# Expert matrices loaded by four transfers of 1 MB and released by quarters, in place of two halves

### What does this kernel compute?

```python
logits = (x @ w_router + b_router).astype(jnp.float32)
top_val, top_idx = lax.top_k(logits, TOP_K)          # 4 of 32
gate = jax.nn.softmax(top_val, axis=-1)
...
def expert_block(args):
    xe, e = args
    gt = jnp.minimum(xe @ w_gate[e] + b_gate[e], SWIGLU_LIMIT)
    up = jnp.clip(xe @ w_up[e] + b_up[e], -SWIGLU_LIMIT, SWIGLU_LIMIT)
    h = gt * jax.nn.sigmoid(SWIGLU_ALPHA * gt) * (up + 1.0)
    return h @ w_down[e] + b_down[e]
```

### What does the change do?

Each matrix is loaded by four transfers of 1 MB, two rows (8 KB) a partition. TensorE waits for a quarter ahead of every second chunk, and adds to one count per matrix kind (`gate_read`, `up_read`, `down_read`) after every second chunk; SyncE waits on that count for each quarter. The counts start at 3, so that quarter h of the last block `used` of an expert is free at 4 `used` + h. `down_done` goes, and ScalarE, which copies the block's result, waits on `down_read` instead; `gate_done` and `up_done` stay for VectorE.

```diff
--- before.py
+++ after.py
@@ -230,13 +230,12 @@
 
             eng.wait_ge(sem("tables_done"), 1)
 
-        def load_halves(eng, buf, src, name, used=None, count=None):
-
-            step = src.shape[1] // 2
-            for h in range(2):
+        def load_quarters(eng, buf, src, name, used=None, count=None):
+
+            for h in range(4):
                 if used is not None:
-                    eng.wait_ge(sem(used[h]), count)
-                eng.dma_start(buf[:, 4 * h:4 * h + 4, :], src[:, step * h:step * h + step, :]).then_inc(sem(f"{name}_{h}"), 16)
+                    eng.wait_ge(sem(used), count * 4 + h)
+                eng.dma_start(buf[:, 2 * h:2 * h + 2, :], src[:, 2 * h:2 * h + 2, :]).then_inc(sem(f"{name}_{h}"), 16)
 
         def weights(v, e):
             return v[bass.ds(e, 1)].rearrange("a p c n -> p (a c) n")
@@ -314,7 +313,7 @@
                 group(s, w_att_v[:, :, s, :], "pw_mm", 4 * (s + 1))
 
             sp.wait_ge(sem("p_mm"), PAIRS)
-            load_halves(sp, WG[0], wg_v[0], "wg0")
+            load_quarters(sp, WG[0], wg_v[0], "wg0")
             sp.wait_ge(sem("o_mm"), PAIRS)
             sp.wait_ge(sem("bias_ready"), 1)
             sp.dma_start(ln1g_bc, ln1_g.broadcast_to([P, D])).then_inc(sem("ln1_in"), 16)
@@ -331,25 +330,25 @@
             sp.dma_start(nkp_v, ktok[:, 0:2, :]).then_inc(sem("k_out"), 16)
             sp.dma_start(nks_v[PAST - NS_:PAST], ktok[0:NS_, 2, :]).then_inc(sem("k_out"), 16)
             sp.wait_ge(sem("ktok_mm"), 6)
-            load_halves(sp, WU[0], wu_v[0], "wu0")
+            load_quarters(sp, WU[0], wu_v[0], "wu0")
             sp.wait_ge(sem("mix_ready"), KC)
-            load_halves(sp, WD[0], wd_v[0], "wd0")
+            load_quarters(sp, WD[0], wd_v[0], "wd0")
             sp.wait_ge(sem("out_mm"), 3)
-            load_halves(sp, WG[1], wg_v[1], "wg1")
+            load_quarters(sp, WG[1], wg_v[1], "wg1")
             sp.wait_ge(sem("k_out"), 32)
-            load_halves(sp, WU[1], wu_v[1], "wu1")
+            load_quarters(sp, WU[1], wu_v[1], "wu1")
             sp.wait_ge(sem("v_out"), 32)
             sp.wait_ge(sem("logit_mm"), 2)
-            load_halves(sp, WD[1], wd_v[1], "wd1")
+            load_quarters(sp, WD[1], wd_v[1], "wd1")
             sp.wait_ge(sem("tables_done"), 1)
 
             with sp.Fori(1, E // 2) as q:
                 for par in range(2):
                     used = sp.value_load(tbl[0:1, bass.ds(q * 2 + (par - 1), 1)], min_val=1, max_val=200)
                     e = sp.value_load(order[0:1, bass.ds(q * 2 + par, 1)], min_val=0, max_val=E - 1)
-                    load_halves(sp, WG[par], weights(wg_v, e), f"wg{par}", ["gate_half", "gate_done"], used)
-                    load_halves(sp, WU[par], weights(wu_v, e), f"wu{par}", ["up_half", "up_done"], used)
-                    load_halves(sp, WD[par], weights(wd_v, e), f"wd{par}", ["down_half", "down_done"], used)
+                    load_quarters(sp, WG[par], weights(wg_v, e), f"wg{par}", "gate_read", used)
+                    load_quarters(sp, WU[par], weights(wu_v, e), f"wu{par}", "up_read", used)
+                    load_quarters(sp, WD[par], weights(wd_v, e), f"wd{par}", "down_read", used)
 
             used = sp.value_load(tbl[0:1, E - 1:E], min_val=1, max_val=200)
             sp.wait_ge(sem("gate_done"), used)
@@ -386,6 +385,8 @@
 
             pool.sem_inc(sem("proj_evac"), 4)
             pool.sem_inc(sem("yadd"), 3)
+            for name in ("gate_read", "up_read", "down_read"):
+                pool.sem_inc(sem(name), 3)
             for name in ("gsig", "h_ready", "y_sb", "hT_ready", "bc_mm", "gath_mm", "sel_ready"):
                 pool.sem_inc(sem(name), 1)
             link(pool.memset(ident, 0.0))
@@ -609,7 +610,7 @@
                 act.wait_ge(sem("gmin"), i + 1)
                 act.wait_ge(sem("h_ready"), i + 1)
                 act.activation(tin, PS[:, 0, 0:256], ACT.Sigmoid, scale=SW_ALPHA).then_inc(sem("sig"), 1)
-                act.wait_ge(sem("down_done"), i + 1)
+                act.wait_ge(sem("down_read"), i * 4 + 7)
                 act.copy(ysb, PS[:, 2, 256:512]).then_inc(sem("y_sb"), 1)
 
 
@@ -1318,18 +1319,18 @@
                                         start=(tt == 0), stop=(tt == 2))
                 ins.then_inc(sem("gath_mm"), 1)
 
-            def gate_or_up(bank, buf, loaded, count, which, half, done, hot_count=None):
+            def gate_or_up(bank, buf, loaded, count, which, read, done, hot_count=None):
 
                 for c in range(KC):
-                    if c % 4 == 0:
-                        pe.wait_ge(sem(f"{loaded}_{c // 4}"), count)
+                    if c % 2 == 0:
+                        pe.wait_ge(sem(f"{loaded}_{c // 2}"), count)
                     if c == 4 and hot_count is not None:
                         pe.wait_ge(sem("hot_ready"), hot_count)
                     for q in range(Q):
                         ins = pe.matmul(PS[32 * q:32 * q + 32, bank, 0:256], xg[:, c, :],
                                         buf[:, c, 256 * q:256 * q + 256], start=(c == 0), stop=False)
-                    if c == KC // 2 - 1:
-                        ins.then_inc(sem(half), 1)
+                    if c % 2 == 1:
+                        ins.then_inc(sem(read), 1)
                 for q in range(Q):
                     ins = pe.matmul(PS[32 * q:32 * q + 32, bank, 0:256], hot[:, 0:1].broadcast_to([96, SLOTS]), bias[which][:, q, :],
                                     start=False, stop=True)
@@ -1361,12 +1362,12 @@
                         pe.wait_ge(sem("xg_ready"), i + 1)
                         pe.wait_ge(sem("gsig"), i + 1)
                         pe.wait_ge(sem("scat_ready"), i + 1)
-                        gate_or_up(0, WG[par], f"wg{par}", q * 16 + 16, 0, "gate_half", "gate_done", i * 2 + 2)
+                        gate_or_up(0, WG[par], f"wg{par}", q * 16 + 16, 0, "gate_read", "gate_done", i * 2 + 2)
                         pe.wait_ge(sem("y_sb"), i + 1)
                         pe.wait_ge(sem("yadd"), i * 3 + 3)
                         combine(i, 0)
                         pe.wait_ge(sem("hT_ready"), i + 1)
-                        gate_or_up(1, WU[par], f"wu{par}", q * 16 + 16, 1, "up_half", "up_done")
+                        gate_or_up(1, WU[par], f"wu{par}", q * 16 + 16, 1, "up_read", "up_done")
                         pe.wait_ge(sem("yadd"), i * 3 + 4)
                         combine(i, 1)
                         pe.wait_ge(sem("sel_ready"), i + 3)
@@ -1379,14 +1380,13 @@
 
                         pe.wait_ge(sem("hT_ready"), i + 2)
                         for ck in range(KC):
-                            if ck % 4 == 0:
-                                pe.wait_ge(sem(f"wd{par}_{ck // 4}"), q * 16 + 16)
+                            if ck % 2 == 0:
+                                pe.wait_ge(sem(f"wd{par}_{ck // 2}"), q * 16 + 16)
                             for n in range(Q):
                                 ins = pe.matmul(PS[32 * n:32 * n + 32, 2, 256:512], hT[:, ck, :],
                                                 WD[par][:, ck, 256 * n:256 * n + 256], start=(ck == 0), stop=(ck == KC - 1))
-                            if ck == KC // 2 - 1:
-                                ins.then_inc(sem("down_half"), 1)
-                        ins.then_inc(sem("down_done"), 1)
+                            if ck % 2 == 1:
+                                ins.then_inc(sem("down_read"), 1)
 
             total = pe.value_load(tbl[0:1, E:E + 1], min_val=1, max_val=200)
             pe.wait_ge(sem("y_sb"), total + 1)
```

### Where does the old version spend its time?

One profiled execution on the slowest core, in us unless ns is written; L12 is line 12 of the kernel. 1 busy time (PEld: TensorE's weight loads), 2 busy tenths in 40 slices (PEclk: granted clock), 3 DMA queues, 4 the chain that ended last, 5 costly groups with the idle time before them and its releaser, 6 DMA issues.

```text
span 1409.5 us, 40780 instructions
## 1 busy us (share of the span) xinstructions
PE 1278.7 (91%) x16754; PEld 729.6 (52%) x16755; DVE 614.3 (44%) x1156; ACT 206.6 (15%) x386; POOL 135.1 (10%) x337
## 2 busy tenths in 40 slices
PE   8999999999988899999989989898897988769994
PEld 5777675576644455545545545454453544335552
DVE  0369994452165243433434334333333333223445
ACT  1111112342111111111111111111010110101111
POOL 2900000000001011001000100100010100001010
PEclk9999999999989999999999999999998999889997
DMA  8333234515679990698998998999999999999996
GB/s 282 115 129 128 86 131 149 187 60 217 240 329 427 428 414 0 268 430 374 413 428 358 430 430 358 429 428 429 430 426 430 428 428 431 426 430 428 428 431 233
DMA packets 57170, 459.68 MB, mean 326 GB/s; under 512 B 5426, under 2 KB 9250, under 8 KB 32539
## 3 DMA queue, kind: packets, MB, share of 16 engines
q1 hardware_dynamic: 56858, 459.03, 78.9%
q10 hardware_dynamic: 289, 0.33, 0.1%
HBM read 455.14 MB, written 4.73 MB: 326 GB/s over the span
## 4 chain that ended last, share of the span: by engine, by line
PE 63%; DMA 32%; DVE 2%; ACT 1%; issue 1%; SPq 0%; another core or an unknown queue 0%; POOLq 0%; POOL 0%; ACTq 0%; DVEq 0%
DMA SB<-in_w_down_dram 27%; PE PS L1329 17%; PE PS L1045 12%; PE PS L1385 10%; PE PS L1317 4%; DMA SB<-in_w_up_dram 4%; PE PS L1344 3%; PE PS L1215 2%; PE PS L1156 2%; PE PS L1111 2%; PE PS L1235 2%; PE PS L1064 1%; PE PS L1071 1%; PE PS L1346 1%; PE PS L1026 1%
## 5 line engine op out<-in xcount | busy, mean ns | idle before, releaser
L1329 PE MATMUL PS<-SB 128*32 128x256 f32 x7424 | 449.4, 394 | 72.8 <-DMA SB<-in_w_up_dram 34.5
L1329 PEld LDWEIGHTS PS<-SB 128*32 128x32 f32 x7424 | 240.9, 113 | 262.9 <-issue 76.2
L1385 PE MATMUL PS<-SB 128*32 128x256 f32 x3712 | 215.6, 381 | 20.2 <-DMA SB<-in_w_down_dram 20.0
L935 DVE SCALAR_TENSOR_TENSOR SB<-PS,SB 128x1024 f32<-128x1024 f32 x176 | 193.7, 1100 | 8.6 <-PE PS L1344 4.0
L945 DVE TENSOR_SCALAR PS<-PS 128x256 f32<-128x256 f32 x58 | 25.1, 432 | 386.3 <-PE PS L1334 386.3
L1045 PE MATMUL PS<-SB 128*128 128x320 f32 x640 | 172.7, 432 | 0.0
L1385 PEld LDWEIGHTS PS<-SB 128*32 128x32 f32 x3712 | 113.3, 110 | 104.7 <-DMA SB<-in_w_down_dram 28.2
L1045 PEld LDWEIGHTS PS<-SB 128*128 128x128 f32 x640 | 121.4, 190 | 50.4
L674 DVE SCALAR_TENSOR_TENSOR SB<-SB 128x350 f32<-128x350 f32 x240 | 118.5, 577 | 0.0
L613 ACT COPY SB<-PS 128x256 f32<-128x256 f32 x58 | 21.6, 372 | 652.8 <-PE PS L1385 652.8
L1317 PE MATMUL PS<-SB 128*32 128x256 f32 (+1 forms) x1416 | 98.2, 391 | 0.0
(11 more groups left out here) (220 smaller groups left out, 891.0 us busy)
## 6 DMA issues: line engine op xcount, KB each, us to landing
SB<-in_w_gate_dram SPq DMA_DIRECT2D x64, 2048.0 KB, 30.3
SB<-in_w_up_dram SPq DMA_DIRECT2D x64, 2048.0 KB, 35.9
SB<-in_w_down_dram SPq DMA_DIRECT2D x64, 2048.0 KB, 39.2
SB<-in_w_in_dram SPq DMA_DIRECT2D x13, 2048.0 KB, 7.7
SB<-in_w_pw_dram SPq DMA_DIRECT2D x2, 2048.0 KB, 9.8
SB<-in_w_att_o_dram SPq DMA_DIRECT2D x2, 2048.0 KB, 7.6
SB<-in_w_out_dram SPq DMA_DIRECT2D x2, 2048.0 KB, 9.0
SB<-in_w_in_dram SPq DMA_DIRECT2D x4, 512.0 KB, 10.1
```

Source lines behind the costliest of these rows:

```text
L935: dve.scalar_tensor_tensor(y, ps, gcol[:, tt:tt + 1], y, ALU.mult, ALU.add).then_inc(sem("yadd"), 1)
L1329: ins = pe.matmul(PS[32 * q:32 * q + 32, bank, 0:256], xg[:, c, :], buf[:, c, 256 * q:256 * q + 256], start=(c == 0), stop=False)
L1385: ins = pe.matmul(PS[32 * n:32 * n + 32, 2, 256:512], hT[:, ck, :], WD[par][:, ck, 256 * n:256 * n + 256], start=(ck == 0), stop=(ck == KC ...
```

### How fast was the old version?

| | before |
|---|---|
| time, median of 3 runs | 1412.66 us (1412.04 to 1412.82) |
| time of the profiled execution | 1411.35 us |
| its span | 1409.5 us |
| TensorE busy | 1278.7 us (91%) |
| VectorE busy | 614.3 us (44%) |
| DMA | 57170 packets, 459.68 MB, mean 326 GB/s |
| share of expert loads | 3 x 64 transfers of 2 MB |

### Faster or slower?

The edit hardly moved the run time (+0.39%).

| | before | changed |
|---|---|---|
| time, median of 11 runs | 1412.7 us (1410.02 to 1414.35) | 1418.03 us (1414.21 to 1422.67) |
| ratio to before | | 1.0039, 95% interval 1.0026 to 1.0052 |
| time of the profiled execution | 1411.35 us | 1417.11 us |
| its span | 1409.5 us | 1415.4 us |

The change makes the kernel 0.4% slower, 5.3 us between the medians, and the profiled span grows by 5.9 us.

The account below looks back on a forecast made before the run. From about 440 us on the kernel was taken as bound by the expert loads; +14 us for packets, -3.5 us for refills and -3.5 us for matmuls left sum to +7 us: 1419.5 us, range 1404 to 1430.

Parts of the forecast that it names:

- +14 us for smaller packets: Expert loads: 8 KB packets in place of 16 KB cost 1.8%, +14 us over 780 us of full DMA.
- -7 us for finer edges: Handovers between loads and TensorE: -3.5 us from earlier refills and -3.5 us from fewer matmuls left after landings.
- that line: Packet time from 2 KB (84 ns) and 16 KB (612 ns): 27.2 GB/s plus about 9 ns; 310 ns at 8 KB.
- Its point at 2 KB: Input weights: 2 KB packets at 393 GB/s and share 1.01, about 84 ns a packet and engine.
- The term of the signals: Expert loads: one more signal per 2 MB and engine, counted with eight more packets as 0.09 us in 4.9 us.
- the 780 us of full DMA: Late stretch, where the last fetch paces TensorE: full DMA time on the path, estimated from windows and the chain.
- 3.5 us for refills that start one quarter sooner: After the queue has idled, the first refill starts 0.9 us sooner, four times: -3.5 us.
- 3.5 us for fewer matmuls left after a landing: TensorE has 0.97 us left, not 1.93 us: 0.5 to 0.97 us at each of five crossings, -3.5 us.
- The way to the other side: 8 KB packets run at the rate of 16 KB ones, only edges count: 1405.5 us; chance of faster 0.29.

### Why was the prediction right?

The forecast was 1419.5 us, 0.5% slower: +14 us for smaller packets and -7 us for finer edges, that is, for refills that start sooner and for fewer matmuls left after a landing. Measured were 1418.03 us and a ratio of 1.0039 (1.0026 to 1.0052). The two effects and their directions are as forecast. Inside the +14 us one term was wrong and another probably short, and how the -7 us divide was not as forecast, so that the total lies so close is partly luck.

**The main cause is the size of the packets.** A quarter of a matrix gives each partition 8 KB in one piece, a half 16 KB. From 1000 to 1200 us, with the DMA engines full in both kernels (share 1.01), the rate fell from 429 to 422 GB/s. Keeping the kernel before with its two transfers of 2 MB, and cutting only its packets to 8 KB, gave the same 422 GB/s and a ratio of 1.0098 (1.0083 to 1.0112), 14.0 us; at 4 KB it was 410 GB/s and 39.4 us. A packet took 160.0, 310.6 and 611.7 ns at 4, 8 and 16 KB: a straight line with 9.4 ns a packet on top of 27.2 GB/s for each engine. The prediction drew that line from 2 KB and 16 KB packets of the kernel before, and read 310 ns off it.

Its point at 2 KB was one window of 1 us, from 195 to 196 us, at 393 GB/s and a share of 1.01. The windows beside it, in the kernel before (the last two figures are the DMA share and GB/s):

```profile
193.00:194.00 1.00, 1.00 (x5) 0.76 (x4) 1.00 (x3) 0.00 (x0) 0.00 (x0) 1.00 0.97 367
194.00:195.00 1.00, 1.00 (x5) 0.68 (x5) 1.00 (x3) 0.00 (x0) 0.00 (x0) 1.00 1.06 406
...
196.00:197.00 1.00, 1.00 (x5) 0.73 (x4) 1.00 (x3) 0.00 (x0) 0.00 (x0) 1.00 1.08 418
```

Taken as they stand, 367 to 418 GB/s would put between 15 and 2 ns on a packet, by the same line. To take the window whose share is that of the late stretch was sound, but a point of 1 us is a narrow base.

**The term of the signals was wrong.** A signal is the small packet by which a transfer reports its landing. The prediction counted eight more packets and one more signal per 2 MB and engine as 0.09 us in 4.9 us, 1.8%, of which some 0.015 us were the signal. No run shows that term. The measured times of packets hold the signals already: 9.5 ns for each of 8 more packets is 0.076 us, 1.55%. With two or four transfers a matrix, 640 or 1281 signals in 200 us, a packet of 8 KB took 310.6 ns alike. Over the 780 us of full DMA that the prediction put on the path, an estimate, 1.55% is 12.1 us and not 14. The run times don't tell these two apart: with 8 KB packets and the edges of before, the kernel took 14.0 us more with two transfers of 2 MB a matrix and 11.9 us more with four of 1 MB, and the intervals overlap (1.0083 to 1.0112, 1.0066 to 1.0107). With 4 KB packets the same sum gives 36 us (24 more packets, 4.6%) where 39.4 us were measured, so the 780 us are, if anything, too short, which makes up for part of the signal's term. The Trainium skill, page "DMA: Bandwidth & Descriptors", section "Anatomy of one DMA — SWDGE (gpsimd) path", calls a signal's write essentially free on this chip, about one cycle. It says so of transfers issued from GpSimd; the trace agrees for these, which SyncE issues (310.6 ns a packet with either number of signals).

**Where it is lost and where it isn't.** From the last time the queue had run dry (856.92 us before, 855.66 us with the change) to the start of the last matmuls (1387.98 and 1394.70 us) the DMA sets the time: 531.06 us became 539.04 us, 1.5% more. In the 281 us before that, three rounds in each of which experts of many blocks let the queue run dry, the changed kernel was 1.6 us faster.

**The edges give back about what was forecast, together.** The prediction had 3.5 us for refills that start one quarter sooner and 3.5 us for fewer matmuls left after a landing. Undoing both in the changed kernel (TensorE waits for two quarters together, SyncE refills two once both are read) moved it from a ratio of 1.0039 (1.0026 to 1.0052) to 1.0086 (1.0066 to 1.0107), 6.6 us; the traces, one execution each, give 6.9 us from 500 us on. At the last landing 1.07 us of matmuls were left in place of 1.93 us. The halves are not settled. With quarter waits alone the kernel already took the time of the change, 1.0038 (1.0024 to 1.0052), a gain that is clear of noise. With quarter refills alone it took 1.0069 (1.0055 to 1.0083), which overlaps the kernel without either, so the 3.5 us of the refills are not shown. In the traces each gives 2.9 us, but the profiled execution with quarter waits alone was the slowest of its five, 1.8 us above their median.

**The way to the other side did not come.** Had 8 KB packets run at the rate of 16 KB ones, the edges alone would have made the kernel about 7 us faster. The rate at 8 KB, 422 GB/s with no other part of the change, rules it out.

The small total hides two larger effects: 12 to 14 us lost in the transfers and 6.6 us won at the edges.

### What carries over to other kernels?

Where the DMA queue was full and set the time, finer pieces did not raise its rate but lowered it (422 GB/s, not 429); they only shorten the handovers. So count the handovers (here four refills and five landings, under 1 us each) against the fixed cost of every added packet (9.4 ns, 1.55% from 16 to 8 KB) over the whole full stretch. A price for a new packet size can be read from two sizes that the kernel uses already, as a line through the time of a packet; here the line held at 4 and at 8 KB. Cut a transfer along the free dimension and not over partitions: cut over partitions, the kernel took 2285.4 us. To keep the long pieces where nobody waits for them is the next thing to try; no run here mixed the two sizes.

### What did the hardware show that was not expected?

- Each half of a matrix was fetched by two transfers, one to partitions 0 to 63 and one to 64 to 127, in place of one to all 128. They ran at 212 GB/s with a DMA share of 1.01, and 16 KB took 1234 ns an engine instead of 612 ns; the kernel took 2285.4 us. The Trainium skill, page "SBUF — State Buffer", section "Door 1: The DMA port swizzle (why `[64,N]` ≈ `[32,N]`)", gives a reason: 64 partitions reach 8 of the 16 ports. By its 27.2 GB/s a port that would be 218 GB/s, an estimate from that page; the trace agrees with 212. The Trainium skill, the same page, section "Can I just issue two DMAs to hit both halves?", says that two such transfers at once serialize, at only 6% over one; here too the second transfer of each pair did not bring the rate above that of 64 partitions.
- SyncE is held back in issuing behind transfers that are still queued, in both kernels. In the changed kernel four issues took 2.92 us when the queue had run dry (at 855.66 us) and up to 10.51 us later; before the change two took 2.15 us and up to 12.05 us. A down transfer landed 26.4 us after its issue (median), against 39.2 us before. The engines stayed full meanwhile (share 1.01, and 310.6 ns a packet as with transfers of 2 MB), so no cost of it is seen.
